# Five PSUM banks for the feed-forward and three for the mixer, with the units of work interleaved in new places

## The diff under test

The pool of the feed side gets banks 0 to 4 and that of the mixer side banks 5 to 7, and PLACES is another string: the same units, each side in its own order, zipped otherwise. Nothing else differs; the slots and times of the loads follow from ORDER.

```diff
 PLACES = (
-    "n62350ca5490007115g370i620",
-    "e31111120000020001010001000014000010100000110000000010000000100000000100010000020100000100101000100000020000000000000000"
...
-    "402302i3o10cb01",
-    "l110000000",
+    "s02720i3680530231705c0lb22",
+    "c11103030000200001001001000010400010000000100000001000000001100010000100000000100000000101000021101001001000000000000000"
...
+    "0737804320c0t6l",
+    "3010000000",
 )
...
-        self.PF, self.PM = Banks(self.T, psum[:4]), Banks(self.T, psum[4:])
+        self.PF, self.PM = Banks(self.T, psum[:5]), Banks(self.T, psum[5:])
```

More of the change, by code:

```diff
@@ L336 @@
 PLACES = (
-    "n62350ca5490007115g370i620",
-    "e31111120000020001010001000014000010100000110000000010000000100000000100010000020100000100101000100000020000000000000000"
[L339 to L347, removed]
-    "402302i3o10cb01",
-    "l110000000",
+    "s02720i3680530231705c0lb22",
+    "c11103030000200001001001000010400010000000100000001000000001100010000100000000100000000101000021101001001000000000000000"
+    "100000100000000100102401300010111000011010100000020101000100000001000010100100100002001012000000111000000010200100100001"
+    "01000000001000010100102000110100010000100100010101000000011102282",
+    "053303102045001333251000400000121200511010310058010423002403201011000350100110321135020132116504328200210002040161000000"
+    "02261214033750300e12240050401100540031085565006",
+    "305220110111100110001001001004400000103000200110100200100000201000001100000000200010110211010000200010101020101100310100"
+    "020010000230000004111023200000041020100062000000003020000300000001000002000100201012002103101000111051000210001100111010"
+    "11020011011020020300020101111113010110100012040013010120122304163",
+    "152022102011001111011300010010000200110001210110020300110102101010003120101000300110021131101000400000201012211002002101"
+    "20001002110240021024102411001100120221001121341",
+    "0737804320c0t6l",
+    "3010000000",
 )
```

## The computation

```python
def trunk_layer(x, pos, conv_buf, ret_s, mem_k, mem_v, ...):
    x = x + 0.5 * swiglu(rmsnorm(x, g_ffn1), w1a, w3a, w2a)       # 1024 -> 4096 -> 1024
    h = rmsnorm(x, g_mix)
    proj = h @ w_in                                               # 1024 -> 3072, six parts
    conv_out, new_buf = conv_mixer(c_a, c_g, conv_buf, ...)       # GLU, causal conv of 31 taps, LayerNorm, swish
    ret_out, new_s = retention_mixer(r_q, r_k, r_v, r_g, ...)     # chunks of 128, state 4 x 128 x 128
    x = x + jnp.concatenate([conv_out, ret_out], axis=-1) @ w_out
    x = x + cross_attn(rmsnorm(x, g_ca), mem_k, mem_v, w_cq, w_co) # 256 memory tokens, 4 heads
    x = x + 0.5 * swiglu(rmsnorm(x, g_ffn2), w1b, w3b, w2b)
    return x, new_buf, new_s

def reference(...):
    for l in range(2):                                            # DEPTH
        mk_p, mv_p = memory_kv(mem_prompt, g_mem[l], w_ck[l], w_cv[l])
        xp, bp, sp = trunk_layer(xp, pos_p, zeros, zeros, mk_p, mv_p, *lw)
        xs, bs, ss = trunk_layer(xs, pos_s, state_conv[l], state_ret[l], cache_mem_k[l], cache_mem_v[l], *lw)
    return rmsnorm(xp, g_final), rmsnorm(xs, g_final), ...        # and the new states and keys
```

## Baseline

| what | value |
|---|---|
| median of 3 runs | 3960.8 us |
| the profiled execution | 3952.95 us, span 3951.1 us on core 4 |
| spans of the eight cores | 3932.7 to 3951.1 us |
| mean granted TensorE clock of core 4 | 0.986 |
| busy: TensorE / VectorE / ScalarE | 3852.2 / 1996.1 / 1131.4 us |
| bytes moved by DMA | 423.81 MB, 107 GB/s |

### One profiled run, no edit

The page is one execution under the profiler, slowest core; times in us unless marked ns, Lnnn a source line. Parts: engine busy times, 40 slices in busy tenths (PEclk is TensorE's granted clock), DMA queues, the critical chain, the costliest instruction groups (busy, mean ns, idle before and its releaser), DMA issues.

```text
span 3951.1 us, 65996 instructions; the slowest of 8 cores (3932.7 to 3951.1 us)
## 1 busy us (share of the span) xinstructions
PE 3852.2 (97%) x23536; PEld 2151.3 (54%) x23536; DVE 1996.1 (51%) x3976; ACT 1131.4 (29%) x2133; POOL 313.7 (8%) x538
## 2 busy tenths in 40 slices
PE   7999989999999999999999999999999999999998
PEld 4666545555555666566654454454445566564443
DVE  3444556553455566544454655544445566435344
ACT  3121422145431123233332211343324221442112
POOL 0000011000000100100000101000000001000000
PEclk9999999999999999999999999999999999999999
DMA  7777676847844456867756247734665437332443
GB/s 153 154 149 133 78 111 123 196 87 144 149 79 75 86 89 146 135 104 109 114 87 75 52 94 153 142 65 103 136 141 96 68 56 158 61 65 58 76 90 100
DMA packets 169528, 423.81 MB, mean 107 GB/s; under 512 B 82592, under 2 KB 93600, under 8 KB 150816
## 3 DMA queue, kind: packets, MB, share of 16 engines
q0 software_dynamic: 78752, 305.43, 48.0%
q1 hardware_dynamic: 90464, 114.18, 10.6%
HBM read 696.26 MB, written 65.92 MB: 193 GB/s over the span
## 4 chain that ended last, share of the span: by engine, by line
PE 93%; DMA 4%; DVE 1%; issue 1%; ACT 1%; POOL 0%; DVEq 0%; SPq 0%; ACTq 0%; POOLq 0%
PE ps L712 45%; PE ps L725 23%; PE ps L937 6%; PE ps L784 6%; PE ps L962 3%; PE ps L773 3%; DMA Ud<-mt 1%; DMA mring<-w_in 1%; PE ps L915 1%; PE ps L883 1%; PE ps L1025 1%; DMA xT<-x 1%; PE ps L698 1%; PE ps L992 1%; PE ps L688 1%; PE ps L1014 1%
## 5 line engine op out<-in xcount | busy, mean ns | idle before, releaser
L712 PE MATMUL ps<-hF,fring 128*128 128x352 bf16 (+2 forms) x10240 | 1890.3, 344 | 15.2 <-DVE hF L1391 13.2
L712 PEld LDWEIGHTS ps<-hF,fring 128*128 128x128 bf16 x10240 | 997.0, 98 | 836.1 <-issue 40.4
L1427 DVE TENSOR_TENSOR gT<-sg,ps 128x512 bf16<-128x512 f32 (+2 forms) x640 | 379.0, 593 | 1272.6 <-PE ps L712 1121.7
L1410 DVE SCALAR_TENSOR_TENSOR xT<-ps,xT 128x384 f32<-128x384 f32 (+2 forms) x1440 | 843.0, 596 | 314.2 <-PE ps L725 165.0
L725 PE MATMUL ps<-gT,fring 128*128 128x512 bf16 (+2 forms) x5120 | 944.4, 343 | 3.4 <-DVE xT L1410 3.4
L1124 ACT ACTIVATE sg<-ps 128x512 f32<-128x512 f32 (+2 forms) x640 | 332.6, 521 | 1507.7 <-PE ps L712 1501.2
L725 PEld LDWEIGHTS ps<-gT,fring 128*128 128x128 bf16 x5120 | 497.3, 98 | 409.5 <-issue 7.5
L784 PE MATMUL ps<-mring,hM 128*128 128x512 bf16 (+1 forms) x1088 | 255.3, 387 | 13.7 <-DMA mring<-w_in 11.5
L937 PE MATMUL ps<-hM,mring 128*128 128x352 bf16 (+2 forms) x1280 | 232.9, 342 | 0.0
L1072 ACT ACT_TABLE_LOAD x157 | 201.4, 1283 | 2.8
L937 PEld LDWEIGHTS ps<-hM,mring 128*128 128x128 bf16 x1280 | 125.0, 98 | 103.6 <-issue 0.5
(11 more groups left out here) (144 smaller groups left out, 2138.3 us busy)
## 6 DMA issues: line engine op xcount, KB each, us to landing
fring<-w1a POOLq DMA_DIRECT2D x64, 512.0 KB, 7.2
fring<-w3a POOLq DMA_DIRECT2D x64, 512.0 KB, 10.3
fring<-w2a POOLq DMA_DIRECT2D x64, 512.0 KB, 8.0
fring<-w1b POOLq DMA_DIRECT2D x64, 512.0 KB, 6.4
fring<-w3b POOLq DMA_DIRECT2D x64, 512.0 KB, 8.8
fring<-w2b POOLq DMA_DIRECT2D x64, 512.0 KB, 7.0
mring<-Td SPq DMA_DIRECT2D x26, 1024.0 KB, 6.8
mring<-w_in POOLq DMA_DIRECT2D x24, 1024.0 KB, 12.1
```

The lines of the kernel that those rows point to most:

```text
L712: q = mm(PF[key][:, 0:w], lhsT=self.wk(dd)[:, k, c0:c0 + 128], rhs=hF[:, k, o:o + w], start=(k == 0), stop=(k == 7))
L1410: q = stt(out=xT[:, dc, x0:x0 + w], in0=P[key][:, 0:w], scalar=scale, in1=xT[:, dc, x0:x0 + w], op0=ALU.mult, op1=ALU.add)
L1427: tt_(out=self.gT[:, fc, o:o + w], in0=self.sg[n % 2][:, 0:w], in1=PF[key][:, 0:w], op=ALU.mult).then_inc(*T.up("gT", (s, g, fc, t), frees ...
```

## Expected

TensorE, busy 3852.2 of 3951.1 us, was taken to bound the kernel. The terms −5 + 10 − 20 − 5 = −20 us, given 60%, made −12 us: 3948 us, range 3915 to 3985 us.

## Timing with the edit

Slower: a run takes 0.72% more time than it did.

The changed kernel is slower by 0.7%: 1.0072 of the kernel before, with a 95% interval of 1.0049 to 1.0094.

The account below looks back on a forecast made before the run.

Parts of the forecast that it names:

- What bounds it: Whole kernel: TensorE bounds it, busy 3852.2 of 3951.1 us, so at most 98.9 us of standing time could go.
- The mixer with three banks: Mixer side: losing a bank, with two left where one is held, adds 5 to 15 us of short waits, summed as +10.
- The strongest way to the other side: Mixer units back to back: a hundred 0.6 us eviction waits give about 4020 us; slower by over 2% got 0.03.
- The fifth feed-forward bank: Feed-forward matmuls at L725 and L712: a fifth bank removes some 5 us of waits for xT or gT release.
- Data waits shortened by the new places: TensorE's data waits: norms and w_in loads moved further from their users save 20 of 50 us.
- The clock: TensorE's granted clock, 0.95 of 2.4 GHz from 430 to 650 us: less standing idle regains some 5 us.

## Afterwards

### Why the prediction was wrong

**The outcome and its cause.** The forecast was 3948 us, a gain of 12 us; the kernel became 0.7% slower, 3980 to 3984 us. The main cause is a shortage of mixer banks: TensorE stood 42.1 us a core waiting for them, where it had stood 3.8 us. With the banks moved alone, at the old places, the kernel took 1.037 of before, with 107.5 us of such waits; the new places bring that down to 42.1 us but not to nothing. The lost bank is not the whole of it. With the new places alone, four banks to each side, the kernel still took 1.010 of before: the mixer then waited only 10.0 us, but the feed-forward waited 25.0 us for its banks instead of 5.9. As far as the waits tell, the new places want five banks for the feed-forward (4.5 us of waits) and four for the mixer (10.0 us), and there are eight.

**What bounds it: right.** TensorE was busy for 97% of the span before and after, with the same 23536 matmuls, and most of the change shows in its standing time (98.9 to 121.0 us). Start and end did not move (73.7 and 73.2 us busy in the first 100 us). That only 98.9 us were to be had bounded the gain; it did not bound the loss. The direction was wrong; measured against the 3960.8 us that the forecast started from, 1.0072 is 3989 us, above the range of 3915 to 3985 us, though the two runs themselves took 3980 and 3984 us.

**The mixer with three banks, put at 10 us: the step that failed.** It measured 38 us (3.8 to 42.1). The estimate took an average, one feed-forward unit of 2.5 us between any two mixer units. The waits lie where there is less than that. In layer 0 half A, where the profile showed 17 to 18.5 us of standing in 220 us already, the new order puts one or two feed-forward units (once four) between o and the next chunk's scores, and seven among the twelve units of the GLU. That stretch of 220 us holds 23.8 us of these waits on one core. There the GLU's products wait for the reader of an earlier one (11.3 us a core in the whole kernel, before: nothing), and the retention's scores for the reader of o, the output of the chunk before (8.2 us, before: nothing). The rest is short waits of the retention, of attention and of the convolution. And the estimate counted the held o as one bank fewer, but not that the turn of three comes round to that very bank at the next chunk's scores. Its reader, a product on VectorE, comes late because VectorE has the rotations of q and k ahead of it: in one case the gate that it needs was ready at 563.4 us and it began at 566.8 us. With the new places, three mixer banks in turn and the eighth bank for o instead of idle, those waits were gone and the mean span was 13.6 us shorter (3982.5 to 3968.9 us). With the old places, o in a bank taken from the feed-forward's five, it was 81 to 98 us shorter (4058.5 to 4075.0 us down to 3977.2 us).

**The strongest way to the other side was the right mechanism.** It said that units standing back to back would wait for evictions that had been hidden, a hundred times 0.6 us, which gives 4020 us. The waits for mixer banks rose from 2 to 52 a core and average 0.8 us. It deserved more than the tail.

**The fifth feed-forward bank, put at 5 us of gain: not there.** With the banks moved alone, at the old places, the waits that it was to remove did go (5.6 us for the reader of xT to nothing), but as many came for the reader of a norm's sum, whose bank the turn of five meets (7.1 us): 5.9 us before, 7.1 us after. At the new places the feed-forward waits 25.0 us with four banks (mixer four) or 22.9 us (mixer three), and 4.5 us with five. The new order leans on the fifth bank, so that its use can't be read from the trace of the old order.

**Data waits shortened by the new places, put at 20 us and weighted by 0.6: the size came, the reason is not shown.** Waits for norms, mixer data and DMA fell from 69.1 to 55.5 us, by 14 us (13.4 to 6.3 for DMA, 16.9 to 13.3 for mixer data, 38.8 to 35.9 for norms and hF). But with the banks moved alone, at the old places, they fell as well, to 53.4 us, and with the new places alone only to 60.8 us. A TensorE that stands for a bank meets its data later, so part of this fall may be the bank waits in another guise.

**The clock, put at 5 us of gain: nothing.** The mean granted clock of the eight cores is 0.989 in both profiled runs. Single stops do cost it: after the stop of 4.42 us for o the next 16 matmuls took 5.30 us instead of 3.62, as the window from 550 to 557 us has a granted clock of 0.76, a mix of 2.4 and 1.2 GHz. What made up for it was not traced.

**The sum.** Listed waits: +38 for mixer banks, -1 for feed-forward banks, -14 for data, together +23 us. The span grew by 31. The rest is not measured piece by piece. Part of it is how a stop is booked: 16 matmuls of 512 columns are listed with 3.62 us, while the next group starts 3.45 us after them when nothing is waited for, so the first 0.17 us of each stop count as busy; 42 more stops make about 7 us, an estimate. The Trainium skill, on the page Perfetto Trace Analysis (section Identifying the Most-Contended Engine), says that the matmul's busy share is no good measure of the distance to the roofline because matmuls are pipelined; this trace agrees, with a busy time that grew by 9.2 us for the same matmuls (slowest core against slowest core).

**Why the new places didn't pay.** With five and three banks they are far better than the old ones, 1.0072 of before against 1.0368. But with four and four they take 1.0097 of before (1.0067 to 1.0126), which can't be told from the 1.0072 (1.0049 to 1.0094). The forecast had given them a gain and no price. Moving the bank at the new places takes away 20 us of waits on one side and adds 32 on the other. The old places with four and four are faster than all six kernels with another order or another split; there neither side waits much: 3.8 and 5.9 us. Why the new places with four and four are slower by 0.97%, some 38 us, where their waits rose by 17 us (81.4 to 98.5), stays open; the traces of the two come from different sessions, in which the kernel before itself took 3952.0 us and 3938.7 us at its fastest.

### What to carry to other kernels

Where results take buffers from a ring in turn, count for each result which earlier one it lands on, and when that one's reader gets its turn on its own engine. An average of buffers and evictions hides the one result that is held long, and taking one buffer away can move the ring onto it. Look for what stands ahead of the reader in its engine's order, too: here it was the rotations of q and k. Whether moving the product ahead of them would save the bank was not tried. Give such a result a buffer of its own before sizing the ring. And a buffer's worth belongs to an order of work: the trace of the old order shows what a further buffer would give to that order, not what a new order will come to need.

The Trainium skill says on the page Perfetto Trace Analysis (section Optimization Strategy) that the same gap repeating on the engine that should be saturated can mean too little SBUF or PSUM for the next tile. This case's trace agrees: five waits for the reader of the retention's o, 10.2 us in all and up to 4.4 us each on one core, come at five of the eight later chunks of one half of a layer in the changed kernel, and there are none where o has a bank of its own.

### What was not expected of the hardware

A stop can cost more than its own length, because the granted clock is lower after it. With the banks moved alone, at the old places, TensorE stood 88 us longer than before, but the mean span of its three runs was 117 to 133 us longer (4058.5 to 4075.0 us against 3941.6 us), and their mean granted clock was 0.982 to 0.986 instead of 0.989; with o in a bank of its own it was 0.989 again. In one stretch of that kernel, core 1, after a stop of 4.70 us:

```profile
565.00 0.59 PE L829 MATMUL ps<-mt 128*128 128x128 bf16 x4 [4.70 <-DVE mt L1607]
565.38 5.90 PE L712 MATMUL ps<-hF,fring 128*128 128x512 bf16 x16
571.11 3.62 PE L784 MATMUL ps<-mring,hM 128*128 128x512 bf16 x16
```

The window from 564 to 572 us has a granted clock of 0.63, a mix of 2.4 and 1.2 GHz: the 16 matmuls after the stop took 5.90 us, and the next 16, of the same size, 3.62 us.

But stops do not explain all of the lost clock. In the same execution cores 1 and 3 stood almost equally long for waits (166.8 and 166.3 us), and yet core 1 took 4093.8 us at a mean clock of 0.976 and core 3 4061.2 us at 0.985. The stretch from 700 to 900 us, core 1 and then core 3:

```profile
700.00:900.00 200.00, 192.42 (x1129) 99.50 (x1128) 97.07 (x179) 34.61 (x64) 20.39 (x30) 0.84 0.74 138
700.00:900.00 200.00, 192.76 (x1256) 102.71 (x1256) 111.91 (x207) 42.76 (x82) 21.05 (x32) 0.98 0.71 141
```

TensorE is as busy on both, but core 1 has a clock of 0.84 against 0.98 and gets through 127 matmuls fewer. What lowered it there stays open.
